# Attention with values held and two heads' probabilities streamed, and scores split over both row halves

## The edit

Heads are taken in the order 0, 2, 1, 3, 4, 6, 5, 7, so that two neighbours lie side by side in the output. For the values, the 128 x 64 values of one block of keys are now the weights, and the turned probabilities of two heads (256 columns) move through; the output lies by channel, in partitions 0 to 63 or 64 to 127. The sums of the softmax are spread over the channels: VectorE writes their reciprocals onto diagonals (`spread`), TensorE multiplies these by ones, VectorE copies the result and multiplies the output by it, straight into the first half of the turned mix. TensorE turns only the state-space half of the mix, before the last head, and the output projection starts with that half. For more than 512 keys, keys from 512 on are stored with the two groups exchanged, the queries are loaded a second time with their halves exchanged (over the index queries, once these are done), and scores of keys 512 to 1023 run in the other row half of the array than those of keys 0 to 511. For up to 512 keys the scores alternate between two PSUM banks. The sections of `plan` have new estimates for stages up to 144 and up to 162.

```diff
+HEAD_ORDER = (0, 2, 1, 3, 4, 6, 5, 7)
...
-            (116, select, select, 0), (144, 8 * (wide + 0.2) + 2, 10 + 7 * nb, 7 + 7 * nb), (162, 9, 56, 40),
+            (116, select, select, 0), (144, 8 * (wide + 0.2) + 4, 12 + 6 * nb, 6 + 5.5 * nb), (162, 9, 52, 38),
             (207, 58, 58, 0))
...
+        qswap = grid(T[:, 512:1024], 4)
...
-        AM = T[:, 2048:3072]
+        AM = spread = T[:, 5120:6144]
         RL = [T[:, 3072:4096], T[:, 4096:5120]]
-        PT = grid(T[:, 5120:6144], NB)
+        PT = grid(T[:, 1024:3072], 2)
...
+        def score_banks(nb, i):
+
+            if nb <= NARROW:
+                return bank(4 + i % 2)[:, 0:nb * P]
+            return SB[:, 0:nb * P]
...
+            def swapped_q_load(b):
+
+                logit.wait(sp, b, HEADS)
+                for to, of in ((0, HD), (HD, 0)):
+                    sp.dma_start(T[to:to + HD, 512:1024], spill[b, of:of + HD, 0:512]).then_inc(m_qq.sem, 16)
...
+                if b + 2 > NARROW:
+                    swapped_q_load(b + 1)
...
-                sc.copy(raw[:, 512:640], bank(3)[:, 0:128])
+                if b < NARROW:
+                    sc.copy(raw[:, 512:640], bank(3)[:, 0:128])
+                else:
+                    for g in range(2):
+                        sc.copy(raw[:, 512 + g * HD:512 + (g + 1) * HD], bank(3)[:, (1 - g) * HD:(2 - g) * HD])
...
+                for i, h in enumerate(HEAD_ORDER):
+                    yield 118 + 3 * i
+                    smax.wait(act, b, i + 1)
+                    sc.activation(RL[i % 2][:, 0:nk], RL[i % 2][:, 0:nk], ACT.Exp, bias=negmax[:, h:h + 1],
                                   accum_out=psums[:, h:h + 1]).then_inc(sexp.sem, 1)
-                    av.wait(act, b, h)
-                    for i, (lo, hi) in enumerate(turns(nb)):
-                        if i:
-                            yield 119 + 3 * h
-                        ptps.wait(act, b, len(turns(nb)) * h + i + 1)
-                        sc.copy(PT.rearrange("p a n -> p (a n)")[:, lo * P:hi * P], PB[:, 0:(hi - lo) * P])\
-                            .then_inc(ptc.sem, 1)
+                    av.wait(act, b, i // 2)
+                    for turn, (lo, hi) in enumerate(turns(nb)):
+                        if turn:
+                            yield 119 + 3 * i
+                        ptps.wait(act, b, len(turns(nb)) * i + turn + 1)
+                        sc.copy(PT[:, i % 2, lo * P:hi * P], PB[:, 0:(hi - lo) * P]).then_inc(ptc.sem, 1)
+                yield 141
+                mixps.wait(act, b, 1)
+                sc.copy(T[:, 512:1024], bank(5)).then_inc(mixTr.sem, 1)
                 yield 144
                 mixr.wait(act, b, 1)
                 ptc.wait(act, b, len(turns(nb)) * HEADS)
                 dot.wait(act, b - 1, 1)
                 sc.copy(TB, h2c).then_inc(h2wide.sem, 1)
-                yield 145
-                mixps.wait(act, b, 1)
-                sc.copy(mixT.rearrange("p a n -> p (a n)"), TURNED).then_inc(mixTr.sem, 1)
                 yield 150
                 outps.wait(act, b, 1)
                 steps(sc.activation(otmp, SB, ACT.Square, accum_out=stat[:, 1:2]))
...
-                def scores(h):
-                    if h:
-                        sread.wait(pe, b, h)
-                    elif nb > SHORT:
+                def scores(i):
+
+                    h = HEAD_ORDER[i]
+                    if i == 0 and nb > SHORT:
                         relu.wait(pe, b, HEADS)
-                    half = slice(h // 4 * HD, h // 4 * HD + HD)
-                    for part in wide_steps:
-                        last = te.matmul(SB[:, part], qT[half, h % 4, :], kT[half, part], start=True, stop=True)
+                    if nb > NARROW:
+                        sread.wait(pe, b, i)
+                    elif i >= 2:
+                        sread.wait(pe, b, i - 1)
+                    if i == 0 and nb > NARROW:
+                        m_qq.wait(pe, b, 48)
+                    for n, part in enumerate(wide_steps):
+                        half = slice((h // 4 ^ n) * HD, (h // 4 ^ n) * HD + HD)
+                        queries = (qswap if n else qT)[half, h % 4, :]
+                        last = te.matmul(score_banks(nb, i)[:, part], queries, kT[half, part], start=True, stop=True)
                     last.then_inc(sps.sem, 1)
 
                 cuts = turns(nb)
 
-                def turn_probs(h, i):
-
-                    ptc.wait(pe, b, len(cuts) * h + i)
-                    lo, hi = cuts[i]
-                    turn(PB, RL[h % 2][:, lo * P:hi * P], hi - lo).then_inc(ptps.sem, 1)
-
-                def values(h):
-                    ptc.wait(pe, b, len(cuts) * (h + 1))
+                def turn_probs(i, part):
+
+                    ptc.wait(pe, b, len(cuts) * i + part)
+                    lo, hi = cuts[part]
+                    turn(PB, RL[i % 2][:, lo * P:hi * P], hi - lo).then_inc(ptps.sem, 1)
+
+                def values(pair):
+
+
+                    h = HEAD_ORDER[2 * pair]
+                    outs = (TOP, LOW_HALF)[h % 2]
+                    cols = slice(h // 2 * P, (h // 2 + 2) * P)
+                    ptc.wait(pe, b, len(cuts) * (2 * pair + 2))
                     for j in range(nb):
-                        last = te.matmul(OB[:, h * HD:(h + 1) * HD], PT[:, j, :],
-                                         vv[:, j, h // 4 * HD:(h // 4 + 1) * HD], start=(j == 0), stop=(j == nb - 1))
+                        if pair == 3 and j == nb // 2:
+                            rspread.wait(pe, b, 1)
+                            for e, half in enumerate((TOP, LOW_HALF)):
+                                last = te.matmul(PB[half, :], ones[:, 0:HD], spread[:, e * 512:(e + 1) * 512],
+                                                 start=True, stop=True)
+                            last.then_inc(av.sem, 1)
+                        last = te.matmul(OB[outs, cols], vv[:, j, h // 4 * HD:(h // 4 + 1) * HD],
+                                         PT[:, :, j * P:(j + 1) * P], start=(j == 0), stop=(j == nb - 1))
                     last.then_inc(av.sem, 1)
 
                 yield 110
                 scores(0)
                 yield 117
                 dot.wait(pe, b - 1, rows_by(PLANS[b - 1], nb, 1 if nb > NARROW else 0))
-                for h in range(HEADS):
-                    if h < HEADS - 1:
-                        yield 117 + 3 * h
-                        scores(h + 1)
-                    yield 118 + 3 * h
-                    sexp.wait(pe, b, h + 1)
-                    turn_probs(h, 0)
+                for i in range(HEADS):
+                    yield 117 + 3 * i
+                    if i < HEADS - 1:
+                        scores(i + 1)
+                    else:
+                        sread.wait(pe, b, HEADS)
+                        turn(bank(5), mix[:, 512:1024], 4).then_inc(mixps.sem, 1)
+                    yield 118 + 3 * i
+                    sexp.wait(pe, b, i + 1)
+                    turn_probs(i, 0)
                     if len(cuts) > 1:
-                        turn_probs(h, 1)
-                    yield 119 + 3 * h
-                    values(h)
+                        turn_probs(i, 1)
+                    if i % 2:
+                        yield 119 + 3 * i
+                        values(i // 2)
                 yield 144
-                mixr.wait(pe, b, 1)
-                turn(TURNED, mix, KC).then_inc(mixps.sem, 1)
+                mixTr.wait(pe, b, 1)
+                pe.wait_ge(s_wout, 16)
                 for j in range(2):
-                    if j == 0:
-                        yield 145.4
-                        mixTr.wait(pe, b, 1)
-                        pe.wait_ge(s_wout, 16)
-                    for k in range(KC):
-                        yield 145.5 + (j * KC + k) * 0.27
+                    for n, k in enumerate((4, 5, 6, 7, 0, 1, 2, 3)):
+                        yield 144.5 + (j * KC + n) * 0.3
+                        if j == 0 and k == 0:
+                            mixr.wait(pe, b, 1)
                         last = te.matmul(SB[:, j * 512:(j + 1) * 512], mixT[:, k, :],
-                                         w_out_sb[:, k, j * 512:(j + 1) * 512], start=(k == 0), stop=(k == KC - 1))
+                                         w_out_sb[:, k, j * 512:(j + 1) * 512], start=(n == 0), stop=(n == KC - 1))
                 last.then_inc(outps.sem, 1)
                 yield 155
                 h2r.wait(pe, b, 1)
@@ -1948,22 +1988,30 @@
                         steps(ve.memset(unseen[:, 0:nk - P], 0.0))
                     steps(ve.tensor_copy(unseen[:, nk - P:nk], causal))
 
-                for h in range(HEADS):
-                    yield 116 + 3 * h
-                    sps.wait(vec, b, h + 1)
-                    if h >= 2:
-                        ptps.wait(vec, b, len(turns(nb)) * (h - 1))
-                    ve.tensor_tensor_reduce(RL[h % 2][:, 0:nk], SB[:, 0:nk], unseen, HD ** -0.5, TAKEN,
```

(26 more changed lines are left out.)

## The program it belongs to

```python
# attention, for each block of 128 queries
score = jnp.einsum('bqh,bqhs->bqs', wib, jax.nn.relu(logits))
_, sel = lax.top_k(score, topk)                     # 256
s = jnp.einsum('bqhgd,bqkhd->bqhgk', qg, k_sel) * (HEAD_DIM ** -0.5)
p = jax.nn.softmax(jnp.where(valid, s, -jnp.inf), axis=-1)
o = jnp.einsum('bqhgk,bqkhd->bqhgd', p, v_sel)
mix = jnp.concatenate([attn_out, ssd_out], axis=-1) @ w_out[l]
# experts, for each block of 128 tokens: 8 heads x 16 experts
u_sel = jnp.take(u, eidx, axis=0)
act = gelu(jnp.einsum('thkd,td->thk', u_sel, xb)) * g
v_sel = jnp.take(v, eidx, axis=0)
f = jnp.einsum('thk,thkd->td', act, v_sel)
```

## The kernel as it stood

| | before |
|---|---|
| median of 3 runs | 3477.05 us (3473.46 to 3478.59) |
| profiled execution | 3482.04 us |
| its span, first to last instruction | 3480.3 us |
| mean granted clock of TensorE | 0.826 |
| busy: TensorE matmuls / weight loads | 2352.6 us (68%) / 1124.3 us (32%) |
| busy: VectorE / ScalarE / GpSimd | 2439.3 us (70%) / 790.9 us (23%) / 2120.3 us (61%) |
| gathers' queue (software_dynamic) | 1088.06 MB, 81.9% of 16 transfer engines |
| HBM read | 1147.54 MB, 334 GB/s over the span |

### Profiler output for the unedited kernel

The page is one execution under the profiler, slowest core; times in us unless marked ns, Lnnn a source line. Parts: engine busy times, 40 slices in busy tenths (PEclk is TensorE's granted clock), DMA queues, the critical chain, the costliest instruction groups (busy, mean ns, idle before and its releaser), DMA issues.

```text
span 3480.3 us, 38470 instructions
## 1 busy us (share of the span) xinstructions
PE 2352.6 (68%) x13284; PEld 1124.3 (32%) x13284; DVE 2439.3 (70%) x5311; ACT 790.9 (23%) x1924; POOL 2120.3 (61%) x2146
## 2 busy tenths in 40 slices
PE   7989964856685667656874667565865668555556
PEld 3756641412241224221431234121532235211111
DVE  1631676677877897779877986889787987844441
ACT  1311212212221222122322232231322222211111
POOL 1000066676767676667666766677766766677775
PEclk9999986797778787888689777988688867977888
DMA  7442089899989998999999999899899998899998
GB/s 285 133 158 70 37 321 393 321 392 357 409 331 402 376 405 313 380 366 374 336 344 376 366 370 324 343 362 392 313 359 362 364 334 300 340 406 409 410 409 330
DMA packets 328269, 1163.51 MB, mean 334 GB/s; under 512 B 38022, under 2 KB 46214, under 8 KB 326154
## 3 DMA queue, kind: packets, MB, share of 16 engines
q0 software_dynamic: 299008, 1088.06, 81.9%
q1 hardware_dynamic: 29066, 72.98, 5.8%
HBM read 1147.54 MB, written 13.37 MB: 334 GB/s over the span
## 4 chain that ended last, share of the span: by engine, by line
PE 33%; DVE 21%; DMA 16%; POOL 15%; issue 10%; ACT 4%; DVEq 0%; ACTq 0%; POOLq 0%
POOL ring L806 14%; DMA ring<-in_peer_v,idxv 7%; DMA ring<-in_peer_u,idxu 7%; PE ps L1476 7%; DVE ring L1745 6%; PE ps L1283 5%; PE ps L1405 3%; DVE W L1940 3%; PE ps L1391 3%; PE ps L1124 3%; PE ps L1446 3%; PE ps L1434 3%; DVE mx L1937 2%; PE ps L1292 1%; ACT W L1032 1%
## 5 line engine op out<-in xcount | busy, mean ns | idle before, releaser
L1476 PE MATMUL ps<-ring,diags 64*64 64x512 f32 x8192 | 1200.2, 714 | 881.3 <-DMA ring<-in_peer_v,idxv 690.1
L806 POOL DMA_INDIRECT ring<-in_peer_u,idxu x1024 | 1066.1, 1041 | 473.6 <-issue 264.7
L806 POOL DMA_INDIRECT ring<-in_peer_v,idxv x1024 | 1022.7, 999 | 393.6 <-issue 260.8
L1745 DVE CUSTOM_DVE_ANT_0 ring<-ring,ps 128x1024 f32<-128x1024 f32 x733 | 879.5, 1215 | 391.0 <-DMA ring<-in_peer_u,idxu 375.6
L1476 PEld LDWEIGHTS ps<-ring,diags 64*64 64x64 f32 x8192 | 343.6, 154 | 1681.6 <-issue 1368.1
L1104 ACT ACTIVATE diags<-ident,wgt 128x64 f32<-128x64 f32 x1024 | 284.4, 337 | 723.2 <-PE ps L1476 714.6
L1745 DVE CUSTOM_DVE_ANT_0 ring<-ring,HX 128x1024 f32<-128x1024 f32 x291 | 348.2, 1221 | 34.2 <-DMA ring<-in_peer_u,idxu 33.4
L1283 PE MATMUL ps<-W,ring 128*128 128x512 f32 (+4 forms) x640 | 212.1, 487 | 11.2 <-ACT ring L872 11.2
L1937 DVE MAX8 mx<-W 128x8 f32<-128x384 f32 (+5 forms) x192 | 171.4, 893 | 4.1
L1940 DVE MATCH_REPLACE8 W<-mx,W 128x384 f32<-128x384 f32 (+5 forms) x192 | 168.2, 876 | 0.0
L768 POOL DMA_DIRECT2D HX<-in_x x7 | 3.7, 531 | 250.1 <-DVE HX L1611 250.1
(11 more groups left out here) (382 smaller groups left out, 2333.1 us busy)
## 6 DMA issues: line engine op xcount, KB each, us to landing
ring<-in_w_ada SPq DMA_DIRECT2D x32, 512.0 KB, 4.2
ring<-in_peer_u,idxu POOLq DMA_INDIRECT x1024
ring<-in_peer_v,idxv POOLq DMA_INDIRECT x1024
spill<-ring SPq DMA_DIRECT2D x7, 1280.0 KB, 4.5
ring<-in_w_ada SPq DMA_DIRECT2D x8, 1024.0 KB, 5.6
W<-spill SPq DMA_DIRECT2D x14, 512.0 KB, 5.3
W<-in_w_in SPq DMA_DIRECT2D x3, 2048.0 KB, 14.9
HX<-in_x POOLq DMA_DIRECT2D x9, 512.0 KB, 4.6
```

The lines of the kernel that those rows point to most:

```text
L806: pool.indirect_dma_start(out=buf, out_offset=None, in_=table[0], in_offset=bass.IndirectOffsetOnAxis(ap=index[:, n:n + 1], axis=0)).then_ ...
L1476: last = te.matmul(dst[outs, cols], diag[(n + m) % GR][half, :], bufs[m][half, cols], start=(n == 0), stop=(n == SLOTS - 2))
L1745: ve.tensor_tensor_reduce(buf, buf, h2c if which is None else TB, 1.0, 0.0, ALU.mult, ALU.add, dots[:, n:n + 1]).then_inc(dot.sem, 1)
```

## On the chip

Change in run time: -1.3%.

The changed kernel takes 3430.83 us (3422.9 to 3432.9), against 3476.61 us for the kernel before on the same chips: 0.9865 of it, 95% interval 0.9848 to 0.9882.

What follows compares the result with a forecast made beforehand. The prediction took the transfer engines, nearly full outside attention, as the bound: 11.5 + 7.7 = 19 us plus 8 more, of which about three quarters, 20 us, takes 3477 to 3457 us, range 3432 to 3483.

Steps and rivals of the forecast that it cites:

- a wash: Attention's value products in the new form: 16 x 0.47 = 7.5 us for two heads against 2 x 3.68, so no gain.
- The split: Attention scores past 512 keys run in the other row half: 1.9 us a head, 38 us of TensorE in all.
- three quarters of a cap: About three quarters of the 27 us that the transfer engines allow, taken as the gain: 20 us.
- The cap: Transfer engines' share in attention rises to 0.94 at most: 19 us in the two widest blocks, 8 for 768 and 640 keys.
- The early turn of the mix: Turning the SSD half early shortens each block's tail by some 2 us, largely taken back by spreading the sums.
- The other side: Extra VectorE passes and two-head order delay dots, expert pairs 2 us in seven blocks: 3491 us; slower has chance 0.12.

## Looking back

### Why the prediction was wrong: the values' new form brought the full clock

**The main cause, which was priced at nothing.** The new form of the value products let TensorE run attention at a higher clock. The prediction called that form a wash: half as many instructions, each twice as long, all priced at the low clock. At one clock that is right: a head's old products took 2.02 us where the clock was full and 3.68 where it was low, and the new form took 1.96 at full clock. But it took the clock as given. In the last attention before (1024 keys), the granted clock was 0.50 (1.2 GHz) for 73.4 us in a row, with TensorE busy for 63.1 of them. With 64 columns of values as weights and the probabilities moving, and nothing else of the change but what that form needs, that stage had a clock of 0.82 and the kernel took 3427.6 us against 3480.4: 52.7 us less. Between the profiled executions of the two, 42.7 of 48.6 us lie in the four blocks of 640 to 1024 keys. Scores that had not been touched fell from 121.6 us in all to 85.3. The order of the work was not the main reason: old products run for two heads at a time gave 3486.2 us against 3477.6, with the clock at 0.63; new products run head by head gave 3438.9 us against 3477.6, at 0.84. Nor was the number of instructions: one head's 128 columns per product, with twice the loads, gave 3429.7 us.

The Trainium skill, "TensorE: Matmul & The Clock Gate", section "What's actually happening", says that the default state is throttled and activity releases the throttle. By that rule a TensorE busy for 63.1 of 73.4 us should have been released; here it was not, while a less busy one (77.3 of 111.1 us, new form alone) had 0.82. So the measurement decides: busy time in the trace does not by itself tell which clock is granted. Why the clock stayed low beside the old form was not shown. The old products do not always run low: the first head's took 2.02 us before the clock fell, and in the kernel before with only the plan's new estimates they took 2.00 us in the head behind 16 expert products. Whether turning only half of the mix, which goes with the new form, brought part of the 52.7 us was not tested by itself.

**The split: right in mechanism, and worth its 20 us only when made alone.** It was to run the two halves side by side, halve a head's 3.78 us of scores, and bring about 20 us. With the split as the only change a head's scores took 2.08 us at the low clock, and the kernel 3456.1 us against 3477.0. The Trainium skill, "TensorEngine Tiling (Array Packing)", section "Theoretical Speedup", gives up to 2x where a dimension is 64 or less. The trace agrees for these 64-channel contractions (3.78 to 2.08 at the low clock, 1.98 to 1.13 at the full one). That 20.9 us met the 20 is in part luck, as the forecast took three quarters of a cap without a reason for the fraction. And it made the split the whole gain. With the other parts in place, taking it back cost only 8.9 us (3439.7 - 3430.8), not clear of the scatter of the runs: at full clock the scores are short anyway.

**The cap: too low.** The prediction capped the gain by the transfer engines: their share could rise to 0.94 in attention, 19 us for the two widest blocks and 8 for those of 768 and 640 keys. In the changed kernel the share over the blocks of 768, 896 and 1024 keys went from 0.94, 0.93 and 0.92 to 0.97, 0.96 and 0.94, so 0.94 was no ceiling. The two widest blocks gave 28.4 us and the one of 768 keys 15.6; the stage of attention over 1024 keys became shorter by 21.2 us (125.9 to 104.7), of which its block kept 14.4. Blocks of up to 512 keys were left out altogether, and the one of 512 keys gave 10.0. Little of that is the values' form, which gave it 3.6 us by itself.

**The plan: left out of the sum.** The new estimates that lay out the gathers were described and never priced. They gave back a third of the gain. With the old ones the changed kernel took 3407.6 us, 69 us below the kernel before; with the new ones alone the kernel before took 3524.5 us against 3477.0. In the attention over 256 keys the transfer engines were busy 0.77 of 49.8 us with the new estimates and 0.90 of 47.4 with the old. That too few gathers were laid there is the likely reading; it was not tested by itself.

**The early turn of the mix and the two places of narrow scores.** The prediction gave the first some 2 us a block, mostly taken back, and the second nothing. Together with the split they are what the changed kernel with the old plan (3407.6 us, 69.4 below the kernel before) has over the values' form alone (52.7 below): 16.7 us. In the profiled executions of these two kernels, which differ by 29.8 us, 19.4 of them lie in the blocks of 256, 384 and 512 keys, each timed from one block's expert numbers to the next's (341.0, 343.9 and 356.0 us against 347.6, 351.9 and 360.8), where no score is split. So there it was one or both of these two parts; they were not timed apart.

**The other side.** The warning was that extra VectorE passes and pairing might cost 2 us in each of seven blocks. Pairing cost 8.6 us with the old products. With the new ones it cost nothing that shows: the same products of one head's 128 columns left the kernel 50.7 us below the kernel before in pairs, and 38.7 below it head by head.

So 45.8 us is 52.7 us from the values' form, then 16.7 from the split, the early turn and the two places of narrow scores, less 23.6 for the plan. Each step is the difference of two gains over the kernel before, taken in this order; in another order the parts weigh differently, as the split shows (20.9 us alone, 8.9 taken out last).

### What to carry to other kernels

Before pricing a matmul at the duration in the trace, read the granted clock of the stretch, and ask whether the change may move it: here a form of product that costs the same at one clock changed the clock of everything around it. Where two forms cost the same at one clock, time both; here the one with 64 weight columns and 128 or 256 moving won over the one with 128 and 64. Where a static plan interleaves two streams, time its constants apart from the code they describe, as they can cost or win as much as the code.

### What the runs showed of the hardware that was not expected

- A TensorE that is busy most of the time can stay at 1.2 GHz: granted clock 0.50 over 73.4 us with 63.12 us of matmuls. What it did before the clock fell and during the stretch was scores, turns, and products with 128 columns of weights and 64 moving.
- Products of the same operands with 64 columns of weights and 128 or 256 moving left the last attention at 0.80 to 0.84, against 0.62. At the full clock a head's products take about the same time in both forms (1.96 us against 2.02).
- Two f32 products of 64 rows in different row halves overlap almost fully: four instructions of 512 columns in 2.08 us at the low clock, 1.13 at the full one, against 3.78 and 1.98 in one half.
